# Experts of a product-key layer computed by dense products with the whole table, gates scattered by accumulating DMAs

**Profile.** The page is one execution under the profiler, slowest core; times in us unless marked ns, Lnnn a source line. Parts: engine busy times, 40 slices in busy tenths (PEclk is TensorE's granted clock), DMA queues, the critical chain, the costliest instruction groups (busy, mean ns, idle before and its releaser), DMA issues. The chain is left out here.

```text
span 2888.8 us, 29088 instructions
## 1 busy us (share of the span) xinstructions
PE 2123.0 (73%) x9450; PEld 1228.2 (43%) x9450; DVE 1695.3 (59%) x3738; ACT 976.4 (34%) x2684; POOL 873.7 (30%) x787
## 2 busy tenths in 40 slices
PE   7999899999979899996998775758745533333333
PEld 3444444445558567785845344536412200000000
DVE  2058824335533432443568889876567787787774
ACT  2012412137840223123345753543633322222220
POOL 0000000014310000000356675777744443444442
PEclk8999999999989999898999768888866765555556
DMA  7124103122235533203699988999999999999997
GB/s 318 57 78 175 59 32 116 59 81 73 71 139 218 192 146 146 88 1 138 206 364 406 338 330 279 352 410 411 369 419 420 419 421 421 413 420 405 418 414 314
DMA packets 148296, 732.26 MB, mean 253 GB/s; under 512 B 16896, under 2 KB 42896, under 8 KB 96944
## 3 DMA queue, kind: packets, MB, share of 16 engines
q0 software_dynamic: 103680, 536.92, 46.9%
q1 hardware_dynamic: 44176, 192.57, 17.6%
q10 hardware_dynamic: 288, 0.90, 0.1%
HBM read 722.92 MB, written 7.42 MB: 253 GB/s over the span
## 5 line engine op out<-in xcount | busy, mean ns | idle before, releaser
L3527 PE MATMUL bank<-ring,xT 128*32 128x512 f32 x1376 | 382.5, 895 | 334.9 <-DVE xT L3363 269.1
L3527 PE MATMUL bank<-second_arena,xT 128*32 128x512 f32 x672 | 258.8, 966 | 212.4 <-DVE xT L3363 201.5
L3340 DVE CUSTOM_DVE_ANT_0 ring<-ring,second_arena 128x1024 f32<-128x1024 f32 x280 | 343.5, 1227 | 120.7 <-DMA ring<-in_peer_experts,experts_stacked 77.8
L495 PE MATMUL bank<-hT,ring 128*128 128x512 f32 (+2 forms) x1168 | 399.7, 504 | 7.1 <-DMA ring<-in_weights 2.5
L3340 DVE CUSTOM_DVE_ANT_0 second_arena<-second_arena 128x1024 f32<-128x1024 f32 x232 | 284.9, 1228 | 94.4 <-DMA second_arena<-in_peer_experts,experts_stacked 71.8
L495 PEld LDWEIGHTS bank<-hT,ring 128*128 128x128 f32 (+1 forms) x1168 | 222.4, 191 | 187.6 <-issue 169.8
L3527 PEld LDWEIGHTS bank<-ring,xT 128*32 128x32 f32 x1376 | 68.8, 141 | 509.0 <-issue 508.1
L3255 POOL DMA_INDIRECT ring<-in_peer_experts,experts_stacked x164 | 180.8, 1102 | 233.2 <-PE bank L3527 187.3
L3255 POOL DMA_INDIRECT second_arena<-in_peer_expert_down,experts x92 | 101.4, 1102 | 462.0 <-DVE experts L3314 412.9
L1416 POOL TENSOR_TENSOR xs_skip<-xs_rows,rows 128x512 f32<-128x512 f32 x16 | 23.9, 1492 | 710.4 <-ACT xs_rows L1294 619.1
L3255 POOL DMA_INDIRECT ring<-in_peer_expert_up,experts_stacked x180 | 206.0, 1144 | 77.6 <-issue 50.6
(11 more groups left out here) (537 smaller groups left out, 3741.2 us busy)
## 6 DMA issues: line engine op xcount, KB each, us to landing
ring<-in_weights SPq DMA_DIRECT2D x66, 2048.0 KB, 8.5
ring<-in_weights SPq DMA_DIRECT2D x14, 1024.0 KB, 8.2
second_arena<-in_weights SPq DMA_DIRECT2D x12, 1024.0 KB, 8.2
decay<-acum_scratch SPq DMA_DIRECT2D x16, 512.0 KB, 5.2
ring<-in_peer_expert_up,experts_stacked POOLq DMA_INDIRECT x180, 7.4
ring<-in_peer_experts,experts_stacked POOLq DMA_INDIRECT x164, 14.7
second_arena<-in_peer_experts,experts_stacked POOLq DMA_INDIRECT x140, 14.9
x_rows<-in_x SPq DMA_DIRECT2D x1, 2048.0 KB, 11.8
```

The source lines that it names most:

```text
L495: last = pe.matmul(held[i][0:wide, 0:self.width], w[:, kk, i * P:i * P + wide], fixed[:, which * ring.depth + kk, :], **flags)
L3340: post(dve, dve.tensor_tensor_reduce(row, row, tokens, 1.0, 0.0, ALU.mult, ALU.add, dots[:, u % 2, at:at + 1]), dotted)
L3527: last = pe.matmul(sums[i][half][blocks(q), :], diag[(u * RK + 4 * g + q) % DR], rows[q][:, half * 512:(half + 1) * 512], start=(h == 0 an ...
```

**Old kernel.**

| | before |
|---|---|
| time, median of 3 runs | 2907.14 us (2906.83 to 2908.92) |
| span of the profiled execution | 2888.8 us |
| TensorE matmul busy | 2123.0 us (73%) |
| VectorE busy | 1695.3 us (59%) |
| ScalarE busy | 976.4 us (34%) |
| GpSimd busy | 873.7 us (30%) |
| mean granted clock of TensorE | 0.835 |
| bytes moved by DMA | 732.26 MB |

**Reference program.**

```python
def peer(h, w_query, query_gain, sub_keys_1, sub_keys_2, expert_down, expert_up):
    ...
        qry = (hb @ w_query).reshape(PEER_BLOCK, PEER_HEADS, PEER_KEY_DIM)
        qry = rms_norm_2(qry, query_gain)
        s1 = jnp.einsum("thd,nd->thn", qry[..., :PEER_HALF], sub_keys_1, ...)
        s2 = jnp.einsum("thd,nd->thn", qry[..., PEER_HALF:], sub_keys_2, ...)
        v1, i1 = lax.top_k(s1, PEER_TOPK)          # 16 of 128
        v2, i2 = lax.top_k(s2, PEER_TOPK)
        cand_s = (v1[..., :, None] + v2[..., None, :]).reshape(PEER_BLOCK, PEER_HEADS, PEER_TOPK * PEER_TOPK)
        cand_i = (i1[..., :, None] * N_KEYS + i2[..., None, :]).reshape(...)
        top_s, pos = lax.top_k(cand_s, PEER_TOPK)
        experts = jnp.take_along_axis(cand_i, pos, axis=-1)
        gates = jax.nn.softmax(top_s, axis=-1)
        u = expert_down[experts]
        vv = expert_up[experts]
        act = jax.nn.gelu(jnp.einsum("thkd,td->thk", u, hb, ...), approximate=False)
        return jnp.einsum("thk,thkd->td", (gates * act).astype(vv.dtype), vv)

def hybrid_layer(x, c, ...):
    ...
    x = x + gate1 * mix
    h2 = modulate(rms_norm_2(x, norm2_gain), shift2, scale2)
    y = peer(h2, peer_w_query, ...)
    return x + gate2 * y
```

**Patch.** The gathers are gone, and with them the dots on VectorE, the diagonals, the stacked copies of indices and gates, the stage that repeats the token rows, and the turning of the tokens to rows. In their place:

- Two tables in DRAM, one for each half of the tokens, hold a gate for every expert and every token (16,384 x 256 floats). They are filled with zeros inside the attention stage of the first block.
- `route` gives, in place of the expert's number, the place of (expert, token) in that table. The gates are normalised on VectorE, and GpSimd issues one indirect DMA per slot that adds 128 gates to the table.
- After all late stages the whole expert table is walked twice, once for each half, in tiles of 128 experts (2 x 128 tiles). For each tile TensorE multiplies the `down` rows, stored transposed, with the 256 tokens (8 products of 128x256), ScalarE takes the Gelu, VectorE multiplies by the tile's gates read back from the table, and TensorE adds the `up` rows weighed so (4 products of 128x512) into four PSUM banks. Rows come in by plain DMAs of two tiles each into four buffers.
- The routing of the first half is woven into the late stages; that of the second half runs on VectorE during the first walk.

The diff, cut to its core (removed lines are those of the functions printed above; `late` loses its last stage):

```diff
+        self.gate_tables = [nc.dram_tensor(f"gate_table{h}", (NKEY * NKEY, H2), F32, kind="Internal").ap() for h in range(2)]
...
+        zeros = sb("zeros", [P, 2048])
+        zeros_made = ctx.enter_context(nc.semaphore("zeros_made"))
+        cleared = ctx.enter_context(nc.semaphore("gate_tables_cleared"))
         block = ctx.enter_context(nc.Block())
         place = [(4, 0), (5, 0), (6, 0), (6, 256)]
+        @block.gpsimd
+        def _(pool):
+            pool.memset(zeros[:], 0.0).then_inc(zeros_made, 1)
+        @block.sync
+        def _(sp):
+            sp.wait_ge(zeros_made, 1)
+            for table in k.gate_tables:
+                flat = table.rearrange("(p a) t -> p (a t)", p=P).rearrange("p (n z) -> p n z", z=2048)
+                sp.dma_start(flat, zeros[:].unsqueeze(1).broadcast_to([P, NKEY * NKEY * H2 // P // 2048, 2048])).then_inc(cleared, 16)
+            sp.wait_ge(cleared, 32)
...
+    DEEP, LEAD = 4, 3
+    units = [(b, a, h) for b in range(2) for h in range(RH) for a in range(HT)]
+    N, early = len(units), HT * RH
...
+        slots = [cut(t.arena, 10752, 4096)]
+        slots += [k.ring[g % SLOTS][:].rearrange("p k n -> p (k n)") for g in query_chunks[1:]]
+        down = [x[:, 0:2048].rearrange("p (s k e) -> p s k e", s=PAIR, k=KD) for x in slots]
+        up = [x[:, 2048:4096].rearrange("p (s d) -> p s d", s=PAIR) for x in slots]
+        gate_in = [k.xT[:, PAIR * n:PAIR * n + PAIR, 0:H2] for n in range(DEEP)]
+        coef = [k.hT[:, n, 0:H2] for n in range(4)]
+        tokens = [halves[b].mixT for b in range(2)]
+        dots = [k.bank[4 + n][:, 0:H2] for n in range(4)]
...
+            for u, (b, a, h) in enumerate(units):
+                i = b * HT + a
+                pool.wait_ge(normed.sem, u + 1)
+                if h > 0:
+                    pool.wait_ge(scattered[i], 16 * RK * h)
+                flat = k.gate_tables[b].rearrange("e (t o) -> (e t) o", o=1)
+                for s in range(RK):
+                    j = h * RK + s
+                    pool.indirect_dma_start(
+                        out=flat, out_offset=bass.IndirectOffsetOnAxis(ap=experts[:, i, j:j + 1], axis=0),
+                        in_=gates[:, i, j:j + 1], in_offset=None, compute_op=ALU.add,
+                    ).then_inc(scattered[i], 16)
+        @block.sync
+        def _(sp):
+            other = Woven(chain(late, "sync", sp, left_stage))
+            other.upto(last_tick)
+            def load_rows(q):
+                s = q % DEEP
+                if q >= DEEP:
+                    sp.wait_ge(summed, PAIR * (q - DEEP + 1))
+                elif s == DEEP - 1:
+                    sp.wait_ge(late_in.used.sem, len(late_in.chunks))
+                elif s > 0:
+                    sp.wait_ge(k.used.sem, query_chunks[s] + 1)
+                sp.dma_start(down[s], d["expert_downT"][q % CHUNKS].rearrange("p (s k e) -> p s k e", s=PAIR, k=KD)).then_inc(rows_in[s], 16)
+                sp.dma_start(up[s], up_rows[q % CHUNKS]).then_inc(rows_in[s], 16)
+            def load_gates(q):
+                b = q // CHUNKS
+                if q % CHUNKS == 0:
+                    for a in range(HT):
+                        sp.wait_ge(scattered[b * HT + a], 16 * NSEL)
+                sp.dma_start(gate_in[q % DEEP], tables[b][q % CHUNKS]).then_inc(gates_in[q % DEEP], 16)
...
+            for q in range(DEEP):
+                load_rows(q)
+            for q in range(DEEP):
+                load_gates(q)
+            sp.wait_ge(late_ring.used.sem, len(late_ring.chunks))
+            load_x(0)
+            for q in range(DEEP, 2 * CHUNKS):
+                load_rows(q)
+                load_gates(q)
+                if q == CHUNKS + 2 * DEEP:
+                    sp.wait_ge(out_ok, 16 * HT)
+                    load_x(1)
+            sp.wait_ge(out_ok, 16 * NT)
...
+            pe.wait_ge(left_stage, 4 * len(late))
+            def products(m):
+                b, q, s = m // TILES, m // PAIR, m % PAIR
+                pe.wait_ge(rows_in[q % DEEP], 32 * (q // DEEP + 1))
+                if m >= 4:
+                    pe.wait_ge(gelued.sem, m - 3)
+                for kk in range(KD):
+                    last = pe.matmul(dots[m % 4], down[q % DEEP][:, s, kk, :], tokens[b][:, kk, :],
+                                     start=(kk == 0), stop=(kk == KD - 1))
+                last.then_inc(dotted, 1)
+            def sums(m):
+                n, q, s = m % TILES, m // PAIR, m % PAIR
+                pe.wait_ge(weighed.sem, m + 1)
+                if m == TILES:
+                    pe.wait_ge(drained.sem, HT)
+                for a in range(HT):
+                    for half in range(2):
+                        last = pe.matmul(k.bank[2 * a + half][:], coef[m % 4][:, a * P:(a + 1) * P],
+                                         up[q % DEEP][:, s, half * 512:(half + 1) * 512],
+                                         start=(n == 0), stop=(n == TILES - 1))
+                last.then_inc(summed, 1)
+            for m in range(LEAD):
+                products(m)
+            for m in range(steps):
+                if m + LEAD < steps:
+                    products(m + LEAD)
+                sums(m)
...
+                v(dve.tensor_scalar(picked[:, 1], picked[:, 1], float(H2), k.const("tok_pos")[:, a:a + 1], ALU.mult, ALU.add))
+                yield
+                post(dve, dve.scalar_tensor_tensor(experts[:, i, mine], picked[:, 0], float(NKEY * H2), picked[:, 1],
...
+            def weigh(m):
+                q, s = m // PAIR, m % PAIR
+                dve.wait_ge(gates_in[q % DEEP], 16 * (q // DEEP + 1))
+                dve.wait_ge(gelued.sem, m + 1)
+                post(dve, dve.tensor_tensor(coef[m % 4], coef[m % 4], gate_in[q % DEEP][:, s, :], ALU.mult), weighed)
...
+            norm_gates(0)
+            for u in range(2, early):
+                routing = route(u)
+                lo, hi = unit_tick(u - 1), unit_tick(u)
+                for tick in range(lo, hi):
+                    other.upto(tick)
+                    step(routing, 3)
+                    if tick == (lo + hi) // 2:
+                        norm_gates(u - 1)
                 step(routing, 40)
+            other.upto(last_tick)
+            norm_gates(early - 1)
+            routing, u = route(early), early
+            for m in range(steps):
+                weigh(m)
+                if m == TILES + 1:
+                    finish(0)
+                if u < N:
+                    step(routing, 5)
+                    if m + 1 == unit_step(u):
+                        step(routing, 40)
+                        u += 1
+                        routing = route(u) if u < N else None
+                if early < u <= N and m + 1 == unit_step(u - 1) + 4:
+                    norm_gates(u - 1)
+            finish(1)
...
+            for m in range(steps):
+                act.wait_ge(dotted, m + 1)
+                if m >= 4:
+                    act.wait_ge(summed, m - 3)
+                post(act, act.activation(coef[m % 4], dots[m % 4], ACT.Gelu), gelued)
+                if u < N and m == unit_step(u) + 1:
+                    soft(u)
+                    u += 1
+                if m == TILES + 6:
+                    store(0)
+            store(1)
...
+    down = a["peer_expert_down_2"][0].reshape(CHUNKS, P, PAIR, KD, P)
+    out["expert_downT"] = np.ascontiguousarray(down.transpose(0, 4, 2, 3, 1)).reshape(CHUNKS, P, PAIR * KD * P)
```

More of the change, by code:

```diff
@@ L2844, in rows_stage @@
     return Stage(6, tensor=tensor, vector=vector, scalar=scalar, sync=sync)
[L2847 to L2888, removed]
 def early_query_stage(k, t, hf, ctx, plan, load):
@@ L2910, in early_query_stage @@
     at = [0, 1, 3, 5, 7, 9]
-    jobs = [(a, side) for a in range(HT) for side in range(2)]
     def sync(sp):
@@ L2942, in scores @@
                 score(m)
[L2944 to L2952, removed]
         yield 0
@@ L2964, in tensor @@
                 scores(0)
-                rows()
             elif n % 4 == 1 and n > 5:
@@ L3000, in scores @@
                 score(m)
[L3002 to L3005, removed]
         yield 0
@@ new lines, in expert_stage @@
+    DEEP, LEAD = 4, 3
+    units = [(b, a, h) for b in range(2) for h in range(RH) for a in range(HT)]
+    N, early = len(units), HT * RH
+    steps = 2 * TILES
+    query_ticks, last_tick = late[0].ticks, sum(stage.ticks for stage in late)
+    open_ticks = last_tick - query_ticks - late[-1].ticks
+    with ExitStack() as ctx:
+        slots = [cut(t.arena, 10752, 4096)]
[6 more added lines that the diff above has]
+        dots = [k.bank[4 + n][:, 0:H2] for n in range(4)]
+        x_back = [cut(t.arena, D * a, D) for a in range(HT)]
+        result = [cut(t.arena, 2048 + D * a, D) for a in range(HT)]
+        experts, gates = t.experts, t.gates
@@ L3149, in expert_stage @@
         soft_out = Signal(ctx, nc, "gate_exps")
[L3150 to L3160, removed]
+        normed = Signal(ctx, nc, "unit_gates_normed")
```

(196 more changed lines are left out.)

166 lines of the change are left out of this document (18 added, 148 removed).

**Outcome.** Slower: a run takes 28.2% more time than it did.

The changed kernel takes 3728.59 us (median of 4 runs, 3725.63 to 3735.22) beside 2908.03 us for the kernel before (also 4 runs). The ratio is 1.282, with a 95% interval of 1.280 to 1.284: 821 us slower. The profiled execution has a span of 3729.4 us.

The account below looks back on a forecast made before the run. It took TensorE's float32 products, walked after the late stages, to bound the kernel: 1870 + 60 + 1799 = 3,729 us of span, and 18 us more as device time, 3,747 us. It predicted 3,745 us, range 3,660 to 3,870.

Parts of the forecast that it names:

- The main cause: In the walk after the late stages, TensorE's float32 products set the time: 256 tiles in a row, 1,799 us.
- nearly halved the traffic of the expert work: In the expert work, 537 MB of gathers become 302 MB of table rows and gates, some 720 us at 420 GB/s.
- A product at 0.862 and 0.447 us, 7.03 us a tile, 1,799 us of walk: In the walk, a tile's four 128x512 products cost 3.45 us and eight 128x256 products 3.58 us, over 256 tiles.
- The clock stays high: TensorE's clock in the walk should stay high, as at 0.99 from 400 to 800 us; 0.95 would cost 90 us.
- DMA at 2.8 us a tile fits below: In each tile of the walk, DMA's 2.8 us, one Gelu, one multiply and the routing fit below 7 us.
- Late stages end at 1,870 us, and 20 us for the clearing: Late stages, alone with routing woven in, end at 1870 us; clearing 34 MB in the attention stage adds 20 us.
- Scatters and first loads 30 us, the end 10 us: Around the walk, the last scatters and the first loads add 30 us and the kernel's end 10 us.
- 18 us more as device time than as span: For the whole kernel, device time was put 18 us above the span of 3,729 us, giving 3,747 us.
- The strongest case for the other side: In the walk, products take half the time, 3.5 us a tile; kernel ends at 2,850 us; faster given 1%.

**Why the prediction was right.**

The prediction was 3,745 us, range 3,660 to 3,870, slower with a chance of 98%; measured were 3728.6 us.

**The main cause held: TensorE's float32 products.** The walk through the whole expert table costs 8 products of 128x256 and 4 of 128x512 for every 128 experts and every half of the tokens, 6.88 us a tile, 256 tiles, all on one engine and all after the late stages (the mixing part of the second half of the tokens, which runs before). In the trace TensorE is busy 1765.83 us of the walk's 1787.20 at full clock. With half of the products with the `up` rows left out, the kernel took 3295.5 us and the span fell by 436 us, where their own time is 256 x 3.43/2 = 439 us; with only an eighth of the table's bytes loaded in nearly all tiles, and every product kept, nothing changed (3730.8 us). So the time is that of the products and not of the loads or of the handshakes.

**Where the 841 us of span come from.** Before, after the last products of the late stages (2042 us), 847 us of expert work were left, because the gathers had run beside those stages. Now the late stages end at 1934 us, 108 us earlier, though they start 20 us later, but the whole expert work is left: 1,795 us to the end. 1795.5 - 846.8 - 108.1 = 840.6 us. The late stages of the kernel before end with this group (first and last start):

```profile
L3051 PE MATMUL bank<-consts,second_arena x64: 167/250/373, 1987.7 to 2042.0; 128*128 128x1 f32 x64
```

By the medians the difference is 821 us and not 841, because the profiled execution of the kernel before (2888.8 us) is some 16 us shorter than its timed ones, whose span lies 2 us below their time (2904.5 of 2906.58). The change nearly halved the traffic of the expert work, as forecast: 537 MB of gathers gave way to 268 MB of rows and 34 MB of gates read back, and 34 MB of zeros are written besides. It took the dots off VectorE too. Both were bought with TensorE time, 2123.0 us of busy time before and 3475.9 us after. The dense form computes every one of 16,384 experts for every token, the sparse one 128.

**The terms, one by one.**

- *A product at 0.862 and 0.447 us, 7.03 us a tile, 1,799 us of walk*: the mechanism was right, the size 33 us too large. The tile took 6.88 us (3.45 + 3.43). The larger figure for the small product came from products between 1327 and 1443 us, where the granted clock was partly 0.90; the walk has 0.99. Reading the record count was the step that mattered: a product shows as two records, and whoever takes the busy time for one record (0.431 and 0.224 us) for that of a product gets a walk near 900 us. By the Trainium skill (FP8 and Floating Point Precision, TensorE Precision Notes) true float32 takes four passes through the array. An estimate from this figure, with one column taken for each cycle of 2.4 GHz, is 4 x 512 / 2.4 = 853 ns, or 0.853 us, for the large product; the trace agrees, with 3.43/4 = 0.858.
- *The clock stays high*: right, 0.99 over the walk.
- *DMA at 2.8 us a tile fits below*: right. With a quarter of the products left, the loads bound at 3.0 us a tile, 397 GB/s.
- *Late stages end at 1,870 us, and 20 us for the clearing*: this was the term that missed, 44 us too early in sum (1,890 to 1,934). The clearing cost what was forecast: TensorE waits 20.3 us at the end of the attention stage, since SyncE holds that stage open until both tables are written. The missing part is nearly all the routing (the choice of the experts, mostly VectorE work) woven into the late stages: with 14 of the first half's 16 routing units and their scatters left out the walk began at 1896 us. The forecast had "with routing woven in" but put no price on it. Whether it is the routing's VectorE time or the scatters that stretches the stages, no run tells apart. Little of it is TensorE's own work: from 1421 us to the start of the walk it was busy 423 us with all the routing and 416 us with two units of it.
- *Scatters and first loads 30 us, the end 10 us*: 21.3 and 8 us. The wait is that for the 16 scatters of the last routing unit, issued after the last late stage.
- *18 us more as device time than as span*: a misreading. The 18 us lie between the median of the kernel before and a profile of another, shorter execution; where time and span belong to one execution they are 2 us apart (3731.28 and 3729.4), so the forecast had 16 us too much.

Together, from the forecast sum of 3,747 us: the walk -33, the span -16, the wait for gates -9 and the end -2 against +44 for the late stages leave 3731 us, the time of the profiled execution. That the sum came within 18 us is in part luck, since misses of 60 us one way and 44 us the other nearly cancelled. That the kernel is far slower is not: the walk's term was 2% off.

**The strongest case for the other side** was that TensorE might take these products in half the time. With the products cut to a quarter, the kernel took 2875 us, only 1% less than before (one run), and 25 us more than that case's 2,850 although its products were fewer still. The case had left out the scatters: with TensorE so short, the second half's gates were not all issued before 2474 us, and TensorE stood still for 121 us between the walks. An estimate from these rows, with a second walk that begins at 2480 us, gives about 2,930 us for half the product time (3.44 us a tile), still slower than the kernel before; the same estimate comes out even with it at about 3.3 us a tile. At float32 a tile needs 6.9. Neither case was run.

**What to carry to other kernels.**

To replace a gather by a dense product, price the dense product first, on the one engine that has to do it: products x time of one, with the time of one taken from a row of the same data type and form, and records counted against the products that the code issues. Halved traffic is worth nothing once another engine has twice the loads' time of work per tile. And look at what the old form overlapped: the gathers ran beside the late stages, while the walk, which needs all banks and the engine that those stages use, can only follow them.

**What the runs showed of the hardware.**

- Issuing an accumulating indirect DMA that scatters 128 gates of 4 bytes holds GpSimd 1.54 us, and the next is issued 1.84 us after it; issuing a gather of rows of 4 KB took it 1.10 us (two groups on line 3255 of the kernel before, 1090 and 1102 ns). The few bytes didn't make it cheaper. From the last issue it took 3.1 us until the gates were in the table and 3.0 us more until they were read back.
- Writing 33.5 MB of zeros to DRAM from one SBUF tile ran mostly at 410 to 430 GB/s and was done 82 us after its issue.
- In the late stages TensorE was given less than its full clock although it was busy: 0.55 from 1600 to 1700 us of the kernel after, where it was 79% busy with chains of short products, and 0.57 in the same window with the early routing left out. In the kernel before, with expert products between them, that stretch had 0.76 at 77% busy. The three windows in this order (length; busy time of TensorE, its weight loads, VectorE, ScalarE and GpSimd, each with its instructions; granted clock, DMA share, GB/s):

```profile
1600.00:1700.00 100.00, 79.12 (x267) 56.51 (x265) 70.02 (x193) 27.32 (x59) 83.85 (x54) 0.55 0.23 1
1600.00:1700.00 100.00, 79.80 (x279) 58.43 (x277) 45.80 (x88) 27.19 (x58) 0.00 (x0) 0.57 0.00 1
1600.00:1700.00 100.00, 77.12 (x364) 40.76 (x364) 83.85 (x200) 62.84 (x196) 71.68 (x66) 0.76 0.93 342
```

At 0.55 it ran nearly all the time at 1.2 GHz, the lower of its two levels. What made the difference was not tried, and the busy share of a row does not tell it: the next 100 us of the kernel after had 0.77 at 65% busy. The Trainium skill (TensorE: Matmul & The Clock Gate, Part 1: The HAM clock gate) says that the clock is gated by how busy the array has recently been; the walk, without a gap and at 0.99, agrees.
